# Samples' paged attention moved out of its own stage into the mixer and the tail

## The edit

The samples block is gone. In the mixer, SyncE loads the K pages one head at a time (16 transfers each); after eight of the passes TensorE spreads four queries over the partitions, and VectorE multiplies and sums, into logits `k.lg`. The mixer's weight stream runs two tiles on, into the out-projection. In the tail, SyncE first issues the 16 log-forget pages, later the 16 V pages (into `k.x`), and brings the residual back after the V sum; TensorE does the bias ahead of out-projection tile 1, the turn into rows ahead of tile 2, the turn of the probabilities ahead of tile 4, and the V sum inside tile 5. The V sum is now 64 products with one column each, with a V page as the stationary operand, where before it was 16 products of 512 columns. The samples' columns of the heads are split and joined to the second half later.

```diff
         state = sb("state", [P, 2, DB])
         kz, vt = ([sb(f"{n}{i}", [P, 2 * P]) for i in range(2)] for n in ("kz", "vt"))
-        att = [sb(f"att{i}", [P, 2, 2 * P]) for i in range(2)]
+        both_att = sb("att", [P, 2, 2, 2 * P])
+        att = [both_att[:, i, :, :] for i in range(2)]
+        prod = both_att[:, :, :, :].rearrange("p a b c -> p a (b c)")
         qxi = [sb(f"qxi{i}", [P, 2, P]) for i in range(2)]
         small = sb("small", [P, 2, 2 * S])
...
+        pages = [k.cat[:, 4:6, 0:S * DA]] * 3 + [arena[:, 0:4 * NT].rearrange("p (a b) -> p a b", b=NT)[:, 0:4:2, 0:S * DA]]
+        k_loaded = [k.sem(f"k_loaded{i}") for i in range(2)]
+        w_o = d["w_o"][L].rearrange("(k p) n -> p k n", p=P)
+        N_POOL = d["cache_k"].shape[1]
+        SPREADS = {14: (0, 0), 20: (0, 1), 23: (1, 0), 29: (1, 1), 32: (2, 0), 33: (2, 1), 37: (3, 0), 38: (3, 1)}
...
                 if n >= 3:
                     sp.wait_ge(lo_done, n - 2)
-                sp.dma_start(k.w_raw[n % 2][:, :, :], w_in[:, :, column(n):column(n) + P]).then_inc(loaded[n % 2], 16)
+                src = w_in[:, :, column(n):column(n) + P] if n < N_TILES else w_o[:, :, P * (n - N_TILES):P * (n - N_TILES) + P]
+                sp.dma_start(k.w_raw[n % 2][:, :, :], src).then_inc(loaded[n % 2], 16)
+
+            def page(n):
+                return sp.value_load(k.pages[0:1, n:n + 1], min_val=0, max_val=N_POOL - 1)
+
+            def load_keys(h):
+                if h == 0:
+                    sp.wait_ge(tapped, 2 * CONV_W - TAPS_EARLY)
+                elif h < 3:
+                    sp.wait_ge(prod_done, 2 * h)
+                else:
+                    sp.wait_ge(scored, NC8 * 3)
+                    sp.wait_ge(turned, 9)
+                    sp.wait_ge(new_done, 9)
+                for n in range(S * NPG):
+                    sp.dma_start(pages[h][:, n % NPG, DA * (n // NPG):DA * (n // NPG) + DA],
+                                 d["cache_k"][L, bass.ds(page(n), 1), :, h, :].rearrange("o p n -> p (o n)")).then_inc(k_loaded[h % 2], 16)
 
...
-            for n in range(5, N_TILES):
+            for n in range(5, N_TILES + 2):
                 load(n)
+                if n in (6, 9, 12, 13):
+                    load_keys({6: 0, 9: 1, 12: 2, 13: 3}[n])
                 if n == 5:
...
                     pe.wait_ge(tok_moved, 3 * h + 3)
+                    if i == 0 and h in (1, 2):
+                        pe.wait_ge(prod_done, 2 * h)
                     if i == 2:
                         pe.wait_ge(o_moved, NC8 * h + 2)
                 else:
+                    if i == 4 and h < 2:
+                        pe.wait_ge(prod_done, 2 * h + 1)
                     pe.wait_ge(o_moved, NC8 * h + i)
...
+            def spread_query(p):
+                h, half = SPREADS[p]
+                ph, at = phase(p)
+                pe.wait_ge(new_done, 3 * h + 2)
+                if h >= 2:
+                    pe.wait_ge(g_scaled, 12)
+                    pe.wait_ge(prod_done, 2 * h + half)
+                elif at == 2:
+                    pe.wait_ge(tok_moved, 3 * ph + 3)
+                else:
+                    pe.wait_ge(o_moved, NC8 * ph + 4)
+                for j in range(4):
+                    s = 4 * half + j
+                    last = pe.matmul((x_bank if h >= 2 else o_bank)[:, P * j:P * j + P], k.q_new[:, h, s:s + 1].to_broadcast([P, P]), ident,
+                                     start=True, stop=True)
+                last.then_inc(q_spread, 1)
+
...
+                    if p % 3 == 2:
...
+            def multiply(p):
+                h, half = SPREADS[p]
+                if half == 0:
+                    dve.wait_ge(k_loaded[h % 2], 16 * S * NPG * (h // 2 + 1))
+                if 2 * h + half >= 1:
+                    dve.wait_ge(lg_done, 2 * h + half)
+                dve.wait_ge(q_spread, 2 * h + half + 1)
+                dve.tensor_tensor(prod, pages[h][:, :, 512 * half:512 * half + 512], bc((x_bank if h >= 2 else o_bank)[:, :], 1, NPG),
+                                  ALU.mult).then_inc(prod_done, 1)
+
+            def reduce(p):
+                h, half = SPREADS[p]
+                dve.wait_ge(prod_done, 2 * h + half + 1)
+                dve.tensor_reduce(k.lg[:, :, 4 * half:4 * half + 4, h], prod.rearrange("p g (s n) -> p g s n", n=DA), AX_X,
+                                  ALU.add).then_inc(lg_done, 1)
...
+                if p in SPREADS:
+                    multiply(p)
                 if p >= 9:
                     for i in tops:
                         normalize(h, i)
+                if p in SPREADS:
+                    reduce(p)
...
+        R = S * HA
+        vp = k.x[:, :, :].rearrange("p a b -> p (a b)")[:, 0:S * NPG * HA * DA].rearrange("p (s g n) -> p s g n", s=S, g=NPG)
+        lots = [raw[0][:, 2 + a:2 + b] for a, b in ((0, 257), (257, 289), (289, 321), (321, 385), (385, 417), (417, 449), (449, 453), (453, 517))]
...
         @block.sync
         def _(sp):
             sp.dma_start(stage, d["state_ffn_conv"][L].rearrange("s r (c n) -> c (s r) n", n=P)).then_inc(s_ready, 16)
+            for n in range(S * NPG):
+                page = sp.value_load(k.pages[0:1, n:n + 1], min_val=0, max_val=N_POOL - 1)
+                sp.dma_start(lf[:, n // NPG, n % NPG, :], d["cache_logf"][L, bass.ds(page, 1)].rearrange(
+                    "o p h -> p (o h)")).then_inc(lf_loaded, 16)
             for hf in range(2):
                 for m in range(KD):
                     if hf or m >= 2:
                         st.load(sp, item_out(hf, m), w_o[:, :, P * m:P * m + P])
+                    if (hf, m) == (0, 4):
+                        for n in range(S * NPG):
+                            page = sp.value_load(k.pages[0:1, n:n + 1], min_val=0, max_val=N_POOL - 1)
+                            sp.dma_start(vp[:, n // NPG, n % NPG, :], d["cache_v"][L, bass.ds(page, 1)].rearrange(
+                                "o p h n -> p (o h n)")).then_inc(v_loaded, 16)
+                    if (hf, m) == (1, 2):
+                        sp.wait_ge(v_summed, 1)
+                        sp.dma_start(k.x[:, :, :], k.x_hold.rearrange("p (a b) -> p a b", b=NT)).then_inc(x_back, 16)
                 if hf == 0:
                     sp.dma_start(d["ffn_conv_sample"][L, :, 0, :], d["state_ffn_conv"][L, :, 1, :]).then_inc(stored, 16)
...
+            def sample_bias():
+                ones, after = const(k, "ones"), const(k, "after")
+                pe.wait_ge(e_ready, 1)
+                pe.wait_ge(lf_loaded, 16 * S * NPG)
+                for pg in range(NPG):
+                    out = slot[2][:, R * pg:R * pg + R]
+                    pe.matmul(out, after, lf[:, :, pg, :], start=True, stop=False)
+                    for later in range(pg + 1, NPG):
+                        pe.matmul(out, ones, lf[:, :, later, :], start=False, stop=False)
+                    last = pe.matmul(out, ones, e_new, start=False, stop=True)
+                last.then_inc(b_ready, 1)
+
+            def sample_rows():
+                pe.wait_ge(lg_ready, 1)
+                pe.wait_ge(qk_ready, 1)
+                for pg in range(NPG):
+                    pe.matmul(slot[2][0:R, BANK + P * pg:BANK + P * pg + P], k.lg[:, pg, :, :].rearrange("p s h -> p (s h)"), ident,
+                              start=True, stop=True)
+                pe.matmul(slot[2][0:R, BANK + PAST:BANK + PAST + 1], qk.rearrange("p s h -> p (s h)"), const(k, "ones")[:, 0:1], start=True,
+                          stop=True).then_inc(rows_ready, 1)
+
+            def sample_probs():
+                pe.wait_ge(prob_ready, 2)
+                for pg in range(NPG):
+                    pe.matmul(slot[2][:, R * pg:R * pg + R], rows[:, P * pg:P * pg + P], ident[0:R, 0:R], start=True, stop=True)
+                pe.matmul(slot[2][:, 2 * R:3 * R], const(k, "ones")[0:R, :], dnew, start=True, stop=True).then_inc(pt_ready, 1)
+
+            def sample_values():
+                pe.wait_ge(pt_moved, 1)
+                pe.wait_ge(v_loaded, 16 * S * NPG)
+                for h in range(HA):
+                    for s in range(S):
+                        for pg in range(NPG):
+                            last = pe.matmul(slot[2][:, BANK + S * h + s:BANK + S * h + s + 1], vp[:, s, pg, DA * h:DA * h + DA],
+                                             pt[:, pg, HA * s + h:HA * s + h + 1], start=(pg == 0), stop=(pg == NPG - 1))
+                last.then_inc(v_summed, 1)
+
             def out_hook(hf, m):
                 def hook(kk):
                     if m == 0:
                         pe.wait_ge(x_lo, KD * hf + kk + 1)
+                    if (hf, m, kk) == (1, 0, 0):
+                        pe.wait_ge(samp_lo, 1)
+                    if hf == 0:
+                        step = {(1, 0): sample_bias, (2, 0): sample_rows, (4, 0): sample_probs, (5, 4): sample_values}.get((m, kk))
+                        if step:
+                            step()
...
```

(153 more changed lines are left out.)

## What the kernel has to compute

```python
def fox_sample(q, k, v, logf, pool_k, pool_v, pool_lf, page_table):
    ...
    k_all = jnp.concatenate([pool_k[page_table].reshape(n, past, HA, DA).astype(k.dtype), k], axis=1)
    v_all = jnp.concatenate([pool_v[page_table].reshape(n, past, HA, DA).astype(v.dtype), v], axis=1)
    lf_all = jnp.concatenate([pool_lf[page_table].reshape(n, past, HA).astype(F32), logf], axis=1)
    cum = jnp.cumsum(lf_all, axis=1).transpose(0, 2, 1)
    logits = jnp.einsum('nqhd,nkhd->nhqk', q, k_all).astype(F32) * scale
    logits = logits + cum[:, :, past:, None] - cum[:, :, None, :]
    ...
    p = jax.nn.softmax(logits, axis=-1).astype(v.dtype)
    return jnp.einsum('nhqk,nkhd->nqhd', p, v_all)

# in decoder_layer, HA = 4 heads of DA = 128:
    mix = jnp.dot(jnp.concatenate([o_a, o_b, o_c], axis=-1), w_o)
    x = x + g1 * rmsnorm(mix, norms[1])
```

## Where the time went without the edit

| | |
|---|---|
| median of 3 runs | 3100.78 us (3095.7 to 3108.07) |
| the profiled execution's own time | 3097.88 us |
| its span in the trace | 3096.1 us |
| busy: TensorE / VectorE / ScalarE / GpSimd | 2880.4 / 1739.7 / 1171.4 / 335.9 us |
| granted TensorE clock, mean | 0.948 of full speed |
| mixer of layer 0, from 315 to 606 us: TensorE / VectorE / ScalarE busy | 284.49 / 109.07 / 110.00 of 291.00 us, clock 0.99 |
| 606 to 644 us, in the samples block of layer 0: TensorE / VectorE busy | 23.55 / 21.25 of 38.00 us, clock 0.64 |

### One profiled run, no edit

One profiled execution on the slowest core, in us unless ns is written; L12 is line 12 of the kernel. 1 busy time (PEld: TensorE's weight loads), 2 busy tenths in 40 slices (PEclk: granted clock), 3 DMA queues, 4 the chain that ended last, 5 costly groups with the idle time before them and its releaser, 6 DMA issues. The chain is left out here.

```text
span 3096.1 us, 44175 instructions
## 1 busy us (share of the span) xinstructions
PE 2880.4 (93%) x17804; PEld 2467.3 (80%) x17804; DVE 1739.7 (56%) x2809; ACT 1171.4 (38%) x1863; POOL 335.9 (11%) x166
## 2 busy tenths in 40 slices
PE   6799999889999999999767999997999999999996
PEld 3587888658778889999726878885788788999995
DVE  1286433336676676676614944334266767676765
ACT  1222233424444445444312413333344444444442
POOL 4112010123000000000042210101320000000000
PEclk7799999989999999999868999997999999999998
DMA  8313111162323233323191221114422333332231
GB/s 313 132 41 107 36 35 35 50 200 79 95 89 95 89 96 96 89 89 96 38 341 51 92 49 36 35 28 144 137 75 89 96 96 92 92 96 89 89 96 65
DMA packets 366881, 293.29 MB, mean 95 GB/s; under 512 B 24189, under 2 KB 308389, under 8 KB 365886
## 3 DMA queue, kind: packets, MB, share of 16 engines
q1 hardware_dynamic: 355472, 284.18, 29.2%
q10 hardware_dynamic: 11214, 6.41, 0.7%
HBM read 267.68 MB, written 23.71 MB: 94 GB/s over the span
## 5 line engine op out<-in xcount | busy, mean ns | idle before, releaser
L1643 PE MATMUL tslot<-g_hi,w_hi 128*128 128x260 f32 (+1 forms) x2496 | 673.3, 324 | 7.6 <-DVE g_lo L2172 6.0
L1643 PE MATMUL tslot<-g_hi,w_lo 128*128 128x260 f32 (+1 forms) x2496 | 667.4, 322 | 0.0
L1643 PE MATMUL tslot<-g_lo,w_hi 128*128 128x260 f32 (+1 forms) x2496 | 665.4, 321 | 0.0
L1643 PEld LDWEIGHTS tslot<-g_hi,w_hi 128*128 128x128 f32 x2496 | 416.5, 190 | 48.7 <-DVE g_lo L2172 6.2
L1643 PEld LDWEIGHTS tslot<-g_hi,w_lo 128*128 128x128 f32 x2496 | 415.6, 190 | 38.0
L1643 PEld LDWEIGHTS tslot<-g_lo,w_hi 128*128 128x128 f32 x2496 | 415.8, 190 | 37.6
L1614 ACT ACTIVATE w_hi<-w_raw 128x1024 fp32r<-128x1024 f32 x292 | 307.1, 1052 | 317.5 <-PE tslot L1961 312.6
L2233 DVE TENSOR_TENSOR cat<-cat,tslot 128x512 f32<-128x512 f32 (+1 forms) x320 | 220.6, 690 | 192.1 <-PE tslot L1961 190.8
L1618 DVE TENSOR_TENSOR w_lo<-w_raw,w_hi 128x1024 fp32r<-128x1024 f32 x256 | 312.0, 1219 | 0.0
L1961 PE MATMUL tslot<-f_hi,w_hi 128*128 128x260 f32 (+1 forms) x1056 | 283.3, 323 | 6.0 <-DVE w_lo L1618 3.7
L1961 PE MATMUL tslot<-f_hi,w_lo 128*128 128x260 f32 (+1 forms) x1056 | 281.9, 322 | 0.0
(11 more groups left out here) (317 smaller groups left out, 4029.7 us busy)
## 6 DMA issues: line engine op xcount, KB each, us to landing
w_raw<-in_ffn_up_dram SPq DMA_DIRECT2D x176, 512.0 KB, 3.7
a_raw<-in_ada_w_dram SPq DMA_DIRECT2D x24, 2048.0 KB, 18.6
w_raw<-in_ffn_down_dram SPq DMA_DIRECT2D x88, 512.0 KB, 3.6
w_raw<-in_w_in_dram SPq DMA_DIRECT2D x46, 512.0 KB, 3.9
w_raw<-in_w_o_dram SPq DMA_DIRECT2D x32, 512.0 KB, 4.0
x_hold<-x_res SPq DMA_DIRECT2D x2, 4128.0 KB
x_res<-x_hold SPq DMA_DIRECT2D x2, 4128.0 KB, 16.0
kp<-in_cache_k_dram SPq DMA_DIRECT2D x32, 256.0 KB, 3.0
```

Of the source, the lines that this page charges most:

```text
L1643: last = pe.matmul(out[:, at + a:at + b], w[:, kk, :], x[:, kk, t0 + a:t0 + b], start=(kk == 0 and first), stop=(kk == KD - 1 and w is w_lo))
```

## Timing with the edit

The edit hardly moved the run time (+0.46%).

The changed kernel took 3112.81 us (median, 3106.21 to 3119.52) against 3096.43 us for the kernel before in the same comparison: a ratio of 1.0046, with a 95% interval of 1.0036 to 1.0057. By this ratio it is slower by some 14 us (the medians are 16 us apart), where 16 to 18 us of gain (3083 us) had been forecast. The granted clock over the whole span is 0.945 (0.948 before), and the span of the profiled execution grew from 3096.1 to 3105.9 us.

The account below looks back on a forecast made before the run. TensorE was taken to bound the mixer (284.49 of 291 us busy). Per layer, 52 us less 10, 14, 2, 1.5 and 17 saves about 8, 16 to 18 us in all: 3083 us, range 3052 to 3108.

Parts of the forecast that it names:

- 52 us per layer would be removed: Between the mixer's last products and the samples block's last write: 52 us per layer go, 104 us over two layers.
- The 10 us for the mixer: Mixer: 32 spreads per layer add 8 us to TensorE; with short waits for keys and VectorE, 10 us.
- The pause: Tail, ahead of tile 1: TensorE waits about 11 us for log-forget pages, plus 3 us for tile 2's weights and clock.
- small steps: Tail, per layer: the softmax behind the V issues costs some 2 us, the small products 1.5 us.
- the V sum at 17 us: Tail, per layer: 128 instructions with a full weight load each, at 0.13 us, about 17 us, all on TensorE.
- The named way to a slower kernel: Residual behind V sum and keys on the weights' queue each stall TensorE 5 to 10 us per layer: 3105 us; slower 0.17.
- Another rival: Experiments' rival, tail: SyncE's queue bounds the tiles; early pages gain under 10 us, both edits give 3085 or more; no chance given.

## Review

### Why the prediction was wrong

The change took the stage of the samples' attention out, spread its parts over the mixer and the out-projection, and made the kernel slower by 0.46% (1.0036 to 1.0057), about 14 us, where a gain of 16 to 18 us was forecast.

**The main cause.** The samples' stage between mixer and tail, 52 us per layer, was gone, and the tail's out-projection grew by as much, from 111.5 to 163.7 us per layer. The mixer's growth of 8.6 us per layer is then the loss. Two things make up most of the tail's growth. The V sum, now 128 instructions with one column each, ran 18.5 of its 23 us at half the clock and left the clock low for the dense products behind it; it set tile 5 of the out-projection back by 25.5 us. The wait for the log-forget pages and what followed from it cost 19 us per layer. With the same V sum spread between dense products, the clock stayed at 1.00 and the kernel took 3089.53 us, 0.9977 (0.9961 to 0.9993) of the time before; with the pages alone loaded early it took 3070.9 us, 0.9913; with the pages early and the V sum in its old form 3055.52 us, 0.9862. Either of the two undone turns the loss into a gain, if a small one (0.2% and 0.9%).

**What held.** That 52 us per layer would be removed was right (53.3 us between mixer and tail became 1.3 us). The 10 us for the mixer were near (9.6 and 7.5 us in the two layers, and TensorE's busy time there grew by 9.0 and 7.5 us, with 64 instructions more). The pause was seen ahead: SyncE's 16 issues took 16.93 us, TensorE waited 11.16 us, 11 had been forecast, and by the end of tile 1 the tail was behind by 14.9 us where 14 had been.

**The size of the miss.** The forecast per layer was 52 us removed, less 10 for the mixer, 14 for the pause, 3.5 for small steps and 17 for the V sum: 7.5 us saved, so 15 us in all by its own sum, a little less than the 16 to 18 us that it names. In layer 0, 51.9 us were removed and 9.6, 14.9, 10.7 and 25.5 us came back: 8.8 us lost. Of the 16.3 us between, the V sum is 8.5, the small steps are 7.2 and the pause is 0.9 us; the rest is 0.3 us the other way.

**The step that failed: the V sum at 17 us.** It had been priced as 128 instructions at 0.13 us, the mean of prompt products that each had 128 columns, at the full clock. At the full clock the price was even too high: 0.106 us each, 13.6 us. But the price has no term for the clock, which the forecast let fall only in the pause. In the trace the engine was busy for 6.00 of 6.00 us and the clock was 0.50. What it did there was to load 128 columns of weights for every one column that it multiplied. The excess is 23 - 13.6 = 9.4 us in the sum, and 2 to 3 us in the dozen dense products behind it, which came every 0.43 us in place of 0.23: some 12 us per layer, and the V sum spread between dense products got 11.4 us of them back. 24 us over the two layers is more than the whole loss.

The trace of the kernel before held a case of this. In the out-projection of layer 0 it has 32 narrow instructions of 44 columns each, with no idle time of TensorE shown ahead of them, and the granted clock falls there too:

```profile
676.99 4.71 PE L1884 MATMUL tmisc<-consts,rc 44*128 44x44 f32 x32
```

```profile
677.00:681.00 4.00, 4.00 (x31) 0.82 0.69 206
681.00:687.00 6.00, 6.00 (x18) 0.55 0.29 87
```

Behind them ten dense products came every 0.43 us. No run changed these products, so that they are the reason is not shown; but the rows say that busy time alone didn't keep the clock up.

The Trainium skill says of weight loads ("TensorE: Matmul & The Clock Gate", section "LDWEIGHTS (loading the stationary operand)") that their time goes by the columns over 1.2 GHz; for 128 columns that gives an estimate of 107 ns. The 0.106 us of the trace agree at the full clock; the 0.20 us at the lower level do not.

**The second step that failed: the small steps, 3.5 us forecast, 10.7 us measured in layer 0.** The softmax and its small products were put at 2 and 1.5 us. They set tile 2 back by 4.1 us, tile 4 by 4.8 us and tile 8 by 1.8 us. Each begins with a wait of 1.6 to 2.2 us for a chain through VectorE, which runs its instructions in order: the logits stand behind the split of the second half, and the probabilities and the samples' low parts behind the squares of the tile just finished, so TensorE can't find them done. Neither these waits nor what came behind the first two, seven or eight dense products every 0.43 us, had been counted. With the log-forget pages loaded early, the wait ahead of tile 2 and the slow products behind it went as well, and 19.1 us per layer came back. Counted so, the pause cost 19 us where 14 had been forecast, and the other small steps 6.6 us.

**The rivals.** The named way to a slower kernel, the residual behind the V sum and the keys on the weights' queue, did not happen. In layer 0 the two kernels keep the same pace from tile 8 on, where the residual is needed, and the mixer grew by what its added products keep TensorE busy. Another rival, that SyncE's queue of V pages, residual and weights bounds the tail whatever TensorE does, fails as well: with the pages early the out-projection gained 19.1 us per layer, with the V sum in its old form 11.0 us, and with both 29.4 us, a sum that one shared queue would not give.

### What to carry to other kernels

Work moved out of a stage of its own between dense products is free only in the gaps of the engine that sets the time there. Here TensorE was already busy in the mixer and the out-projection, so the moved products and the short waits that came with them took the 52 us back. When products multiply one column for 128 columns of weights, as here, spread them between dense ones or turn the operands round, and read the granted clock of that stretch: a busy engine is no sign of a fast one. Ahead of a first use right behind a barrier, issue the small transfers in the stage before, where the queue is idle: here 16 issues took SyncE 16.93 us for log-forget pages of 2 KB, nearly as long as the 17.82 us for V pages of 256 KB.

### What the runs showed of the hardware that was not expected

- The granted clock fell to 0.50 while TensorE was busy without a gap: some 88 instructions in a row, each of which loads 128 x 128 weights and multiplies one column, over 18.5 us. With 512 columns for 32 columns of weights the clock stayed at 1.00 over 14 us, and with three dense products for every eight of the one-column instructions it stayed at 1.00 over 25 us. What in these instructions lets the clock fall is not shown.
- The instructions with one column slow down with the clock, from 0.106 to 0.20 us, and their weight loads with them: the records of these loads last 187 to 338 ns in the changed kernel, and 187 to 192 ns where the same instructions were spread and the clock stayed at 1.00.
- A wait of TensorE as short as 2.2 us was followed by a stretch at the lower level: behind the wait that ended at 660.96 us came six small and three dense products at the old pace, and then some eight dense products every 0.43 us before the pace went back to 0.23 us.
